# A decoder layer on eight cores: more places for weights in SBUF, half-size high-part tiles, and a new order of loads and engines

## The edit

- Places: three more 8 KB places behind the six of the ring (29, 30, 34), paid for by the scratch given to the program's DMA descriptors (`dynamic_dma_scratch_size=1024`), by high parts kept in two 4 KB tiles, one for each half slot (before two of 8 KB), and by overlaying small tiles. Place 18 (`MEM_AT`) held the memory keys and values and is now a ring place; they move onto dead buffers.
- The attention scratch of the memory heads moves, so that place 22 is free after `mix.0` (before: after `values.5`).
- Places lent until a given slot: `q_n`, `q_m`, `hi`, `mem_hi` are new, `k_m` goes, `ang` is used for longer or shorter by its slot.
- ORDER is written as one list for each of TensorE, ScalarE and VectorE; LOAD_ORDER is new. Before the load of `mem.4` it names 28 slots of `o0`, `o1`, `m` and `gu`, before the change 20.

```diff
 ORDER = """
...
-    slot.o0.0 y.0 sq.q_r.0 rstd.q_n sq.k_n1.0 sum.q_r.0
...
-    slot.uv.0 soft.3 m_add.1 p_norm.2 mem_lo.1 lo.m.0.0 apply.q_m p_norm.3 lo.m.0.1 lo.m.1.0 mem_lo.2 mem_lo.3
-        hi.m.0.1
-    slot.m.0 m_sq.2 hi.m.1.1 mem_hi.5 mem_hi.6 hi.m.2.0 m_sq.3 mem_lo.4 lo.m.1.1 m_add.2 mem_lo.5 m_add.3 mem_lo.6
...
+    slot.xs.0 slot.xs.1 slot.xs.2 slot.xs.3 slot.qa.0 slot.xs.4 slot.xs.5 slot.qa.1 slot.qa.2 slot.qa.3
+    slot.qa.4 slot.xs.6 slot.qa.5 slot.qa.6 slot.qa.7 sum.x.0 slot.xs.7 fold.kr slot.cm.0 fold.qa slot.cm.1
...
+    values.0 sum.k_n0.1 slot.uq.0 slot.uq.1 fold.uq turn.1 values.1 sum.q_n.0 slot.o0.0 sum.q_r.0 slot.o0.1
+    slot.o1.0 swap.1 sum.k_n1.1 scores.2 scores.3 slot.o0.2 slot.o1.1 slot.o0.3 slot.o1.2 turn.2 turn.3 mix.0
+    slot.o1.3 slot.uv.0 slot.m.0 slot.m.1 slot.m.2 slot.o1.4 slot.o0.4 slot.m.3 slot.m.4 slot.m.5 slot.m.6
+    slot.o0.5 sum.mem.0 slot.m.7 sum.k_m.0 sum.k_m.1 scores.4 slot.o1.5 scores.5 turn.4 turn.5 values.4 values.5
+    slot.o0.6 slot.o1.6 slot.o0.7 slot.o1.7 fold.o0 fold.o1 slot.gu0.0 slot.gu0.1 slot.gu0.2 sum.h.1
...
 LOAD_ORDER = """
...
-    cm.5 cm.6 m.4 m.2 o1.2 o1.1 o1.3 mem.0 mem.2 uq.0 uv.0 causal o0.4 mem.1 o0.3 mem.3 o0.1 m.0 m.1 m.6 o1.5 o1.4
-    m.7 o0.5 m.3 o1.6 mem.4 o0.6 mem.5 o1.7 o0.7 m.5 mem.6 gu0.0 gu0.1 mem.7
...
+    gu0.0 o1.2 cm.5 o0.7 cm.7 mem.0 uq.0 o0.6 o1.7 o0.5 o0.3 o1.3 o0.0 uv.0 o1.4 gu0.1 o1.1 causal mem.1 m.6
+    o0.2 o0.1 mem.2 gu0.2 m.1 mem.3 m.0 gu0.3 m.3 m.2 m.5 m.7 gu0.4 o0.4 gu0.5 gu0.6 mem.4 m.4 mem.5 gu0.7 gu1.0
+    gu1.1 mem.6 mem.7 o1.6 o1.5
...
+RING_PLACES = (18, 29, 30, 34)
+
+LENT_PLACES = {"ang": 24, "win": 25, "k_r": 26, "ckv": 27, "k_n": 9, "c_turned": 10,
+               "q_n": 31, "q_m": 32, "hi": 33, "mem_hi": 35}
...
+HI_UNITS = [(i, c) for i in SPLIT for c in range(2)]
+HI_TILE = {u: n % HT for n, u in enumerate(HI_UNITS)}
+HI_BEFORE = {u: HI_UNITS[n - HT] if n >= HT else None for n, u in enumerate(HI_UNITS)}
...
-                       MEM_PLACE: after_stage("values.5"), PT_PLACE: after_stage("values.5"),
+                       OWN_PLACE: after_stage("values.5"), X_PLACE: after_stage("values.5"),
+                       PT_PLACE: after_stage("mix.0"), HI_PLACE: LAST_MEM,
...
-    free_after.update({r: LAST_MEM for r in HI_PLACES + (OWN_PLACE, X_PLACE)})
...
-    nc = bass.Bass("TRN2", target_bir_lowering=False)
+    nc = bass.Bass("TRN2", target_bir_lowering=False, dynamic_dma_scratch_size=1024)
...
-        HI_AT_BYTE = RING + 6 * 8 * KB
-        OWN_AT = HI_AT_BYTE + HL * 8 * KB
+        HI_AT_BYTE = RING + 9 * 8 * KB
+        OWN_AT = HI_AT_BYTE + HT * 4 * KB
...
-        k_m, v_m = at("k_m", [P, HM, MEM], MEM_AT), at("v_m", [P, MEM // P, HM * P], MEM_AT + 4 * KB)
+        k_m, v_m = at("k_m", [P, HM, MEM], OWN_AT), at("v_m", [P, MEM // P, HM * P], R2 + 16 * KB)
...
-        w_hi = [at(f"w_hi{r}", [P, SLOT], HI_AT_BYTE + r * 8 * KB, F32R) for r in range(HL)]
+        w_hi = [at(f"w_hi{r}", [P, SLOT // 2], HI_AT_BYTE + r * 4 * KB, F32R) for r in range(HT)]
```

More of the change, by code:

```diff
@@ L54 @@
 SLOT = 2048
-HL = 2
+HT = 2
 XW = RANK + 2 * GA * DA + ROPE
@@ L96 @@
 ORDER = """
[L97 to L127, removed]
@@ L128 @@
-    slot.uq.0 sum.q_m.0
-    slot.uq.1 turn.1 fold.uq sum.k_n0.1 copy_turned.1 values.1 rstd.k_n0 sq.q_n.0 sum.q_n.0
-    slot.o0.0 y.0 sq.q_r.0 rstd.q_n sq.k_n1.0 sum.q_r.0
[L131 to L138, removed]
@@ L139 @@
-    slot.uv.0 soft.3 m_add.1 p_norm.2 mem_lo.1 lo.m.0.0 apply.q_m p_norm.3 lo.m.0.1 lo.m.1.0 mem_lo.2 mem_lo.3
-        hi.m.0.1
-    slot.m.0 m_sq.2 hi.m.1.1 mem_hi.5 mem_hi.6 hi.m.2.0 m_sq.3 mem_lo.4 lo.m.1.1 m_add.2 mem_lo.5 m_add.3 mem_lo.6
[L142 to L164, removed]
+    slot.xs.0 slot.xs.1 slot.xs.2 slot.xs.3 slot.qa.0 slot.xs.4 slot.xs.5 slot.qa.1 slot.qa.2 slot.qa.3
+    slot.qa.4 slot.xs.6 slot.qa.5 slot.qa.6 slot.qa.7 sum.x.0 slot.xs.7 fold.kr slot.cm.0 fold.qa slot.cm.1
+    slot.cm.2 slot.cm.3 turn_v.0 sum.ckv.0 slot.cm.4 slot.cm.5 sum.q_a.0 slot.cm.6 slot.cm.7 turn_c.0 sum.k_a.0
@@ new lines @@
+    fold.cm turn_c.1 turn_c.2 turn_c.3 sum.k_r.0 scores.0 slot.uk.0 sum.c_q.0 sum.q_m.0 turn.0 swap.0 scores.1
+    values.0 sum.k_n0.1 slot.uq.0 slot.uq.1 fold.uq turn.1 values.1 sum.q_n.0 slot.o0.0 sum.q_r.0 slot.o0.1
+    slot.o1.0 swap.1 sum.k_n1.1 scores.2 scores.3 slot.o0.2 slot.o1.1 slot.o0.3 slot.o1.2 turn.2 turn.3 mix.0
+    slot.o1.3 slot.uv.0 slot.m.0 slot.m.1 slot.m.2 slot.o1.4 slot.o0.4 slot.m.3 slot.m.4 slot.m.5 slot.m.6
+    slot.o0.5 sum.mem.0 slot.m.7 sum.k_m.0 sum.k_m.1 scores.4 slot.o1.5 scores.5 turn.4 turn.5 values.4 values.5
@@ new lines @@
+    slot.o0.6 slot.o1.6 slot.o0.7 slot.o1.7 fold.o0 fold.o1 slot.gu0.0 slot.gu0.1 slot.gu0.2 sum.h.1
+    hi.xs.0.0 x_sq.0 x_hi.0 hi.xs.0.1 hi.xs.0.2 hi.xs.1.0 hi.xs.0.3 x_sq.1 x_hi.1 x_hi.2 hi.xs.1.1 x_sq.2
+    hi.xs.2.0 hi.xs.2.1 x_hi.3 x_sq.3 hi.xs.3.0 x_hi.4 hi.xs.3.1 x_sq.4 hi.xs.4.0 hi.xs.4.1 x_sq.5 hi.xs.5.0
+    x_hi.5 x_hi.6 hi.xs.5.1 x_sq.6 hi.xs.6.0 x_sq.7 hi.xs.6.1 x_hi.7 hi.xs.7.1 hi.xs.7.0 lift.qa rstd.x c_sq.0
+    lift.kr sq.k_a.0 hi.uk.0.1 c_sq.1 c_sq.2 sq.q_a.0 c_sq.3 sines.0 rstd.ckv rstd.q_a c_hi.0 hi.uk.0.0 lift.cm
@@ new lines @@
+    copy_c.0 rstd.k_a copy_c.1 c_hi.1 sq.k_r.0 c_hi.2 c_hi.3 rstd.k_r copy_c.2 copy_c.3 exp.0 sq.c_q.0 sq.q_m.0
+    rstd.c_q sq.k_n0.0 sq.k_n0.1 rstd.q_m copy_turned.0 exp.1 lift.uq rstd.k_n0 sq.q_n.0 sq.q_r.0 copy_turned.1
+    y.0 rstd.q_n mem_hi.0 sq.k_n1.0 sq.k_n1.1 rstd.q_r rstd.k_n1 exp.2 m_sq.0 exp.3 copy_turned.2 copy_turned.3
+    hi.m.0.0 mem_hi.1 mem_hi.2 mem_hi.3 hi.m.0.1 keep_mix.0 keep_mix.1 m_sq.1 m_sq.2 mem_hi.4 mem_hi.5 y.1
+    mem_hi.6 hi.m.1.0 m_sq.3 hi.m.1.1 hi.m.2.0 hi.m.2.1 hi.m.3.0 hi.m.3.1 m_sq.4 mem_hi.7 mem_hi.8 mem_hi.9
@@ new lines @@
+    m_sq.5 hi.m.4.0 mem_hi.10 hi.m.4.1 mem_hi.11 m_sq.6 hi.m.5.0 mem_hi.12 m_sq.7 mem_hi.13 hi.m.5.1 mem_hi.14
+    hi.m.6.0 mem_hi.15 hi.m.6.1 hi.m.7.0 hi.m.7.1 rstd.mem sq.k_m.0 sq.k_m.1 rstd.k_m exp.4 exp.5 copy_turned.4
+    copy_turned.5 y.2 lift.o0 lift.o1 sq.h.0 sq.h.1 rstd.h
+    lo.xs.0.0 x_lo.0 lo.xs.0.1 lo.xs.0.2 lo.xs.1.0 lo.xs.0.3 x_lo.1 lo.xs.1.1 x_add.1 x_lo.2 x_add.2 lo.xs.2.0
+    lo.xs.2.1 own.0 x_add.3 x_lo.3 lo.xs.3.0 own.1 lo.xs.3.1 x_lo.4 x_add.4 lo.xs.4.0 lo.xs.4.1 x_lo.5 lo.xs.5.0
@@ new lines @@
+    x_add.5 lo.xs.5.1 x_lo.6 x_add.6 lo.xs.6.0 own.2 x_lo.7 lo.xs.6.1 setup.0 x_add.7 own.3 x_add.8 lo.xs.7.1
+    lo.xs.7.0 evac.ckv2 evac.ckv0 evac.ckv1 evac.va evac.ka angles.0 c_add.1 c_add.2 take.q_a evac.ckv3 c_add.3
+    apply.ckv evac.kr evac.va_T lo.uk.0.0 lo.uk.0.1 take.c_q apply.k_a apply.q_a c_lo.0 c_lo.1 c_lo.2 c_lo.3
+    soft.0 evac.uk0 apply.k_r tree.c_q.0 evac.uk1 p_norm.0 take.q_m cosine.0 apply.c_q evac.uk3 evac.uk2 soft.1
+    rope.0 p_norm.1 apply.q_m take.q_n take.q_r apply.q_n apply.q_r rope.1 soft.2 soft.3 p_norm.2 p_norm.3
@@ L165 @@
+    mem_lo.0 mem_lo.1 lo.m.0.0 lo.m.0.1 mem_lo.2 m_add.1 mem_lo.3 m_add.2 lo.m.1.0 lo.m.1.1 mem_lo.4 mem_lo.5
+    lo.m.2.0 mem_lo.6 lo.m.2.1 lo.m.3.0 m_add.3 lo.m.3.1 mem_lo.7 mem_lo.8 m_add.4 mem_lo.9 m_add.5 lo.m.4.0
+    lo.m.4.1 m_add.6 mem_lo.10 lo.m.5.0 m_add.7 mem_lo.11 lo.m.5.1 mem_lo.12 lo.m.6.0 mem_lo.13 lo.m.6.1
+    lo.m.7.0 m_add.8 mem_lo.14 mem_lo.15 lo.m.7.1 evac.mk1 evac.mk2 evac.mk3 evac.mk0 evac.mv0 evac.mv1 soft.4
+    soft.5 p_norm.4 p_norm.5 h.0 h.1 h.2 h.3 tree.h.0
 """
@@ L193 @@
 LOAD_ORDER = """
-    gains first.0 piece.0 piece.1 first.1 piece.2 piece.3 xs.1 x.1 x.2 xs.2 xs.6 smalls xs.3 x.3 qa.2 qa.0 xs.4
-    qa.1 x.4 x.5 xs.5 qa.5 xs.7 qa.4 qa.3 x.6 x.7 uk.0 cm.0 qa.7 o0.2 qa.6 o0.0 cm.3 cm.1 cm.2 cm.7 cm.4 uq.1 o1.0
-    cm.5 cm.6 m.4 m.2 o1.2 o1.1 o1.3 mem.0 mem.2 uq.0 uv.0 causal o0.4 mem.1 o0.3 mem.3 o0.1 m.0 m.1 m.6 o1.5 o1.4
-    m.7 o0.5 m.3 o1.6 mem.4 o0.6 mem.5 o1.7 o0.7 m.5 mem.6 gu0.0 gu0.1 mem.7
+    gains first.0 piece.0 piece.1 first.1 piece.2 piece.3 xs.1 x.1 x.2 qa.0 xs.2 x.3 xs.6 xs.3 qa.2 x.4 xs.5
+    xs.4 qa.1 x.5 smalls qa.7 x.6 cm.1 qa.3 cm.6 qa.4 x.7 xs.7 cm.3 qa.6 qa.5 uk.0 cm.2 o1.0 cm.0 uq.1 cm.4
+    gu0.0 o1.2 cm.5 o0.7 cm.7 mem.0 uq.0 o0.6 o1.7 o0.5 o0.3 o1.3 o0.0 uv.0 o1.4 gu0.1 o1.1 causal mem.1 m.6
+    o0.2 o0.1 mem.2 gu0.2 m.1 mem.3 m.0 gu0.3 m.3 m.2 m.5 m.7 gu0.4 o0.4 gu0.5 gu0.6 mem.4 m.4 mem.5 gu0.7 gu1.0
+    gu1.1 mem.6 mem.7 o1.6 o1.5
 """
 N_BASE = 9
[L203 to L207, removed]
+(OWN_PLACE, SWA_PLACE, X_PLACE, C_PLACES, HI_PLACE, KN_PLACE, CT_PLACE, KR_PLACE, PT_PLACE, Y_PLACE) = (
+    11, 12, 13, (14, 15), 16, 19, 20, 21, 22, 23)
+RING_PLACES = (18, 29, 30, 34)
+LENT_PLACES = {"ang": 24, "win": 25, "k_r": 26, "ckv": 27, "k_n": 9, "c_turned": 10,
+               "q_n": 31, "q_m": 32, "hi": 33, "mem_hi": 35}
+LENT_SLOT = {"ang": ("qa", 6), "win": ("uk", 0), "k_r": ("cm", 4), "ckv": ("cm", 2), "k_n": ("cm", 7), "c_turned": ("qa", 6),
+             "q_n": ("o0", 0), "q_m": ("uq", 0), "hi": ("m", 0), "mem_hi": ("o1", 3)}
+LENT_FROM = {"q_n": LAST_X, "q_m": LAST_X, "hi": LAST_C, "mem_hi": LAST_OWN}
 LENT_UNTIL = {n: AT[LENT_SLOT[n]] for n in LENT_PLACES}
```

(105 more changed lines are left out.)

26 lines of the change are left out of this document (14 added, 12 removed).

## The program it belongs to

```python
def reference(x, mem, positions, ...):
    h = x
    hn = rms_norm(h, attn_norm_g)
    q_a, k_a, v_a, c_q, c_kv, k_r, q_m = jnp.split(hn @ w_in, IN_SPLITS, axis=-1)
    # 16 query heads of 64, 2 key heads, window 128, ALiBi, sinks
    y_a = swa_sink_attention(rms_norm(q_a), rms_norm(k_a), v_a, positions, sinks)
    # 4 heads, latent rank 512, rope part of 64
    q_b = rms_norm(c_q) @ w_uq
    kv_b = rms_norm(c_kv) @ w_ukv
    y_b = mla_causal_attention(rms_norm(q_b nope), rope(rms_norm(q_b rope)),
                               rms_norm(kv_b nope), rope(rms_norm(k_r)), kv_b values)
    # 4 heads of 128 over the memory
    k_m, v_m = split(rms_norm(mem) @ w_mem_kv)
    y_m = memory_cross_attention(rms_norm(q_m), rms_norm(k_m), v_m)
    h = h + concat(y_a, y_b, y_m) @ w_out
    fn = rms_norm(h, ffn_norm_g)
    return h + (silu(fn @ w_gate) * (fn @ w_up)) @ w_down
```

## Baseline

| | before |
|---|---|
| time, median of 2 runs | 632.85 us (632.35 to 633.35) |
| profiled execution, its own time | 632.43 us |
| span of the profiled core | 630.8 us (cores: 623.8 to 630.8) |
| TensorE busy | 499.2 us, 79% |
| VectorE, ScalarE busy | 141.6 us (22%), 122.5 us (19%) |
| data moved | 198.81 MB, mean 315 GB/s |
| mean granted TensorE clock, slowest core | 0.973 |

### Its profile

How to read it: one execution, slowest core, us unless ns; L and a number is a source line. 1 busy time by engine, 2 the same in 40 slices (tenths; PEclk the granted TensorE clock), 3 DMA queues, 4 the chain that set the end, 5 groups by cost and what they waited for, 6 DMA issues and landing times.

```text
span 630.8 us, 7167 instructions; the slowest of 8 cores (623.8 to 630.8 us)
## 1 busy us (share of the span) xinstructions
PE 499.2 (79%) x2480; PEld 256.9 (41%) x2480; DVE 141.6 (22%) x269; ACT 122.5 (19%) x214; POOL 5.7 (1%) x28
## 2 busy tenths in 40 slices
...
GB/s 222 277 321 337 341 345 348 286 158 328 279 202 84 317 340 335 333 341 345 350 347 320 344 345 345 351 344 323 344 347 344 344 338 327 347 345 341 332 351 236
DMA packets 32577, 198.81 MB, mean 315 GB/s; under 512 B 4256, under 2 KB 5408, under 8 KB 10656
## 3 DMA queue, kind: packets, MB, share of 16 engines
...
## 4 chain that ended last, share of the span: by engine, by line
PE 45%; SPq 30%; DMA 18%; issue 3%; ACT 2%; DVE 2%; ACTq 0%; DVEq 0%
SPq L581 29%; PE bank L778 20%; DMA raw<-w_down 6%; DMA raw<-w_gate_up 5%; PE bank L656 4%; PE bank L657 4%; PE bank L658 4%; DMA x_sb<-xT 2%; DMA raw<-w_mem 2%; DMA raw<-w_out 2%; PE bank L802 1%; PE bank L888 1%; DMA raw<-w_x 1%; PE bank L747 1%; PE bank L694 1%
## 5 line engine op out<-in xcount | busy, mean ns | idle before, releaser
L778 PE MATMUL bank<-raw,hg 128*64 128x512 f32 x704 | 166.0, 610 | 44.6 <-DMA raw<-w_gate_up 43.2
L778 PEld LDWEIGHTS bank<-raw,hg 128*64 128x64 f32 x704 | 51.0, 139 | 151.5 <-issue 151.4
L778 PE MATMUL bank<-raw,hid 128*64 128x512 f32 x176 | 42.8, 601 | 24.5 <-DMA raw<-w_down 23.4
L802 PE MATMUL bank<-raw,hid 128*64 128x256 f32 x352 | 43.7, 383 | 22.5 <-DMA raw<-w_down 22.4
L1344 DVE TENSOR_TENSOR w_lo<-raw,w_hi 128x1024 fp32r<-128x1024 f32 (+3 forms) x36 | 37.3, 1043 | 56.9 <-ACT w_hi L1035 56.9
L1467 DVE TENSOR_TENSOR silu_sb<-bank,rstd_x 128x256 f32<-128x256 f32 x11 | 4.7, 424 | 194.9 <-PE bank L863 194.9
L656 PE MATMUL bank<-xg_hi,w_hi 128*128 128x512 f32 (+1 forms) x96 | 35.0, 364 | 14.3 <-DVE xg_lo L1377 14.3
L1141 ACT ACTIVATE lifted<-bank 128x512 f32<-128x512 f32 (+1 forms) x17 | 9.9, 590 | 184.9 <-PE bank L778 184.9
L1035 ACT ACTIVATE w_hi<-raw 128x1024 fp32r<-128x1024 f32 (+3 forms) x36 | 32.9, 931 | 57.3 <-PE bank L721 22.8
L802 PEld LDWEIGHTS bank<-raw,hid 128*64 128x64 f32 x352 | 28.4, 136 | 38.0 <-issue 32.2
L778 PE MATMUL bank<-raw,y_sb 128*64 128x512 f32 x128 | 32.3, 651 | 3.9 <-DMA raw<-w_out 3.0
...
## 6 DMA issues: line engine op xcount, KB each, us to landing
...
```

The costliest lines, as they stand in the source:

```text
L778: last = mm(bank[BANK[name]][half * T:(half + 1) * T, 0:width], x[:, c], w[:, o:o + width], start=c == 2 * parts[0], stop=c == 2 * parts[- ...
L802: last = mm(bank[b][half * T:(half + 1) * T, LEFT], hid[:, c], w[:, o:o + BLK // 2], start=c == 0, stop=c == FB * BC - 1)
```

## Expected

The prediction took the weight stream's progress to bound the kernel. Its terms, 15 for places, - 3 given back, + 3 for TensorE, took 15 us off 632.85 to 618 us, range 611 to 628.

## Timing with the edit

Change in run time: -1.3%.

The changed kernel took 624.09 us (median of 9 runs) against 632.46 us of the kernel before (8 runs): 0.9871 of the time, 95% interval 0.9853 to 0.989, so 8.4 us faster. The forecast was 618 us, in a range of 611 to 628: the way and the range held, but the gain is 1.3%, not over 2%, to which the forecast gave its largest chance (0.62), and a little more than half of the 15 us forecast. Ratios here leave disturbed runs out, while the medians hold all runs.

What follows compares the result with a forecast made beforehand.

Steps and rivals of the forecast that it cites:

- What bounds the kernel: Whole kernel: progress of the weight stream sets the end; from 400 us queues are full at 342 GB/s.
- The holes close: Stream holes in 125 to 140, 160 to 190 and 190 to 205 us, about 30 us together; stream runs further ahead.
- Names and places go together: Memory slots: 20 instead of 15 places hold slots; 28 instead of 20 slots named ahead of the first held memory load.
- The worth of five places, 15 us: End of the memory slots: five more places, each a 1.05 MB slot of 3.07 us at 342 GB/s, give 15 us.
- 3 us given back behind it: Last memory slot through memory attention: fewer places come free, so the full stream should idle about 3 us.
- The attention itself: Memory attention: ends at about 260 us, roughly 11 us after the last memory slot.
- TensorE 2 to 3 us earlier: In the hole windows TensorE idles some 4 us; slots there earlier should return 2 or 3 of them.
- An early hole in the stream is never made up: Whole stream: queues are full from 400 us, so earlier holes, about 30 us together, stay lost.

## Review

### Why the forecast had the right way and too large a gain

- **What bounds the kernel: right.** From 300 us on the weight stream runs at about 342 GB/s and TensorE waits for it, so the time is set by how many megabytes have come when that stretch begins. The changed kernel had 2.8 MB more at 280 us on its slowest core, 8.2 us of stream, and was 8.4 us faster. The Trainium skill ("DMA: Bandwidth & Descriptors", Where 436 GB/s comes from) puts the limit of the memory at about 358 GB/s for each core; the trace has 342, a little below it.
- **The holes close: right.** The forecast said that more places, with more loads named ahead of the held ones, let the stream run on while TensorE works on split slots. The lead was 7.5 MB at 205 us. **The main cause of the measured gain is that the three new ring places hold gate/up slots by the end of the memory slots:** with these places kept from the gate/up and down slots, all else unchanged, the kernel took 638.48 us where a kernel with them, like the change but for one activation load, took 631.92 us and the kernel before 640.19 us. That is 6.6 of 8.3 us. At its last memory matmul each core then had 72.3 MB instead of 74.4, two slots less.
- **Names and places go together: right, and underrated.** With all places but nine gate/up loads named behind the loads that wait for the memory buffer, the kernel took 1.02 times the time of before; the rate in 190 to 205 us fell to 87 GB/s. The issuing engine spent 44.9 us in four waits for that buffer, and the DMA share in 190 to 205 us was 0.22. The Trainium skill ("DMA: Bandwidth & Descriptors", Anatomy of one DMA — SWDGE (gpsimd) path) says that a semaphore wait happens on the issuing sequencer and that the DMA engines don't wait; these waits of the issuing engine agree.
- **The worth of five places, 15 us: right.** The forecast was five slots of 3.07 us. At its own last memory matmul each core of the changed kernel has 74.4 MB, in the mean 4.9 MB more than before (69.5), which is 14.3 us.
- **3 us given back behind it: right in size.** The lead in time goes from 11.2 us at the last memory matmul (14.3 less TensorE's 3.1, next point) to 8.2 us at the first gate/up slot (81.0 against 78.1 MB, TensorE 0.4 us later, means of the cores): 3.0 us. The attention itself was mistaken: it was put at about 11 us and took 14.2 us before, 12.0 after.
- **TensorE 2 to 3 us earlier: this step failed.** It was 3.1 us later at its last memory matmul in the mean of the cores (243.7 against 240.6 us), and 1.1 us later on the slowest core (247.0 against 245.9). The idle time that the forecast wanted back, in the three holes of before, only fell from 3.9 to 2.9 us (slowest cores), and in the first 120 us TensorE was busy 102.2 us in the mean instead of 106.1. As the stream has the same 74.4 MB on each core when that core gets there, a core that gets there later is behind by the whole delay: 14.3 - 3.1 - 3.0 is 8.2 us, where the mean of the spans fell by 7.8 us and the time by 8.4. So the forecast was 7 us too high, 6 of it by this term (+3 forecast, -3.1 measured). Within the changed kernel's own run, the cores that finish the memory slots six microseconds later end four to five later. With a third of the products for the memory values left out, the output slots behind the attention began 1.9 us earlier and the spans were 2.6 us shorter, in the mean.
- **An early hole in the stream is never made up: this step failed too.** The forecast valued the holes of before by it. The changed kernel had 0.9 MB less at 40 us and 1.3 MB less at 120 us, and led by 7.5 MB at 205, all on the slowest cores. And with its hole around 30 us closed by a later activation load the time stayed the same (0.9892 of before against 0.9871). In the changed kernel the stream stands at the limit of its places until the memory attention, so what it lost or won before that counts for nothing. The sum did not use this step: it counted places.

Still open: why TensorE is later in the first 120 us. It is so on four cores above all (0, 3, 4 and 6), busy 99.1 to 100.8 us there, while the other four are at 104.4 to 105.2 and the cores of the kernel before at 104.9 to 107.5. The hole around 30 us is not the reason. With four tiles for high parts instead of two half-size ones, and one ring place less, TensorE was busy even less, 99.7 us, but as both were changed at once the tiles are not cleared. The order of projection slots and of their loads is left as well, and was not tried apart. The old orders on the new places, and the new orders on the old places from the start, were not tried either; so the last 1.7 us are not divided among orders and lent regions.
